# RWKV scan: preparation and closing in steps of 512 tokens instead of 128, the decays of a pair of heads made among the fill

### What is the reference?

```python
decay = jnp.exp(-DECAY_SCALE * sigmoid(w0 + jnp.tanh(dw) @ w_up))
a = sigmoid(a0 + da @ a_up)
g = sigmoid(dg) @ g_up
kk = heads(k * k_k)
kk = kk / jnp.maximum(jnp.sqrt(jnp.sum(kk * kk, -1, keepdims=True)), 1e-12)
k = k * (1.0 + (a - 1.0) * k_a)
def step(S, inp):
    sa = jnp.einsum('bhvk,bhk->bhv', S, kk_t)
    S = S * w_t - sa[..., None] * (kk_t * a_t) + v_t[..., None] * k_t
    return S, jnp.einsum('bhvk,bhk->bhv', S, r_t)
s_last, o = lax.scan(step, s0, xs)
on = (o - mean(o)) * lax.rsqrt(var(o) + GN_EPS) * lnx_w + lnx_b
out = (on + sum(r * k * r_k) * v) * g
```

### What was edited?

Preparation and closing work on halves of a pair (512 tokens, four tiles): 8 of each instead of 32. Preparation of a half starts 12 slots ahead of its first tile and takes 10 slots; closing has ten named steps, in the slots 7 to 11 and 19 to 23 (slot 0 is the one after the half's four tiles have all begun their 7 slots), and for the last half in the ten slots from 7 on. The logarithms and the exponentials of both stand in the same two slots. The decays of pairs 1 to 3 are made by six single matmuls and sigmoids each, put into the fill. The keys scaled by a chunk's last decay (KB) are no longer made: the state is multiplied by that decay after the update (WC). The scaled r is written over r, the outputs go directly to the mixed rows instead of a small buffer.

```diff
+HW = 4 * P
+N_HALF, HALF_SLOTS, PREP_LEAD, N_PREP = N_PAIR * TP // HW, 4 * TILE_LAG, 12, 10
+POST = dict(zip((7, 8, 9, 10, 11, 19, 20, 21, 22, 23),
+                ("mean", "center", "square", "var", "spread", "log", "exp", "norm", "gate", "out")))
+POST_LAST = dict(enumerate(POST.values(), 7))
-SAMPLE_FIRST, SAMPLE_STEPS = (N_PAIR - 1) * TILE_LAG * N_TILE + 2, 26
+SAMPLE_FIRST, SAMPLE_STEPS = (N_PAIR - 1) * TILE_LAG * N_TILE + 8, 26
 def slots():
-    for s in range(-TILE_LAG, TILE_LAG * (N_ALL - 1) + N_STAGE + N_POST):
+    for s in range(-PREP_LEAD, HALF_SLOTS * N_HALF + max(POST_LAST) + 1):
...
-        prep = (n + 1, i) if n + 1 < N_ALL else None
-        g, t = divmod(s - N_STAGE, TILE_LAG)
-        post = (g, t) if 0 <= g < N_ALL and t < N_POST else None
+        h, r = divmod(s + PREP_LEAD, HALF_SLOTS)
+        prep = (h, r) if h < N_HALF and r < N_PREP else None
+        h, t = divmod(s - HALF_SLOTS, HALF_SLOTS)
+        name = (POST_LAST if h == N_HALF - 1 else POST).get(t)
+        post = (h, name) if h >= 0 and name else None
 def fill_plan():
...
-        first, last = (period * j if j else -TILE_LAG), period * (j + 1) - 2 * ADA_PAIR - 1
+        first, last = (period * j if j else -PREP_LEAD), period * (j + 1) - 2 * ADA_PAIR - 1
+        steps[6 * KT:6 * KT] = [("lwa", j + 1, n, 0) for n in range(6)]
 def sets_before_scan():
-    yield from (("z", 0), ("z", 1), ("z", 2), ("lw", 0), ("la", 0), ("z", 3), ("lw", 1), ("la", 1), ("z", 4))
-    for j in range(2, N_PAIR):
-        yield from (("lw", j), ("la", j))
+    yield from (("z", 0), ("z", 1), ("z", 2), ("lw", 0), ("la", 0), ("z", 3), ("z", 4))
 # TensorE, fill
+                elif kind == "lwa":
+                    rows, (t0, t1) = slice(64 * (n // 3), 64 * (n // 3) + 64), CHUNKS[n % 3]
+                    pe.wait_ge(*when(*unit_free(BEFORE[unit])))
+                    mm(banks[:, bank, 0:t1 - t0], m.lorw[rows, 0, x * P:x * P + P], m.lora[rows, t0:t1])                         .then_inc(*sig("pe", ("lwa_done", x, n)))
 # ScalarE, fill
+                elif kind == "lwa":
+                    (t0, t1), bank = CHUNKS[n % 3], BANK["lwa", x, n]
+                    if n == 0 and x >= 2:
+                        ac.wait_ge(*when("prep_done", 2 * (x - 2) + 1))
+                    ac.wait_ge(*when("lwa_done", x, n))
+                    act(m.LWA[:, x % 2, n // 3, t0:t1], banks[:, bank, 0:t1 - t0], ACT.Sigmoid, ("lwa_made", x, n),
+                        bias=vec(("rwkv_w0", "rwkv_a0")[n // 3], x))
 # TensorE, the sums (mean, var, gate, kk, bonus): 512 columns and the whole bank each
+    def sums(lhs, rhs, step):
+        mm(around, lhs, rhs).then_inc(*sig("pe", step))
 # VectorE, the state
-        stt(m.S1, m.S, m.E1[:, g % 3, ch, C64:C64 + 1], D, ALU.mult, ALU.add)
+        WC = m.WC[:, h % 2, 2 * (g % 4) + ch:2 * (g % 4) + ch + 1]
+        tt(m.S1, m.S, D, ALU.add)
+        ts(m.S1, m.S1, WC, ALU.mult)
         ve.wait_ge(*when("state_new", g, ch))
-            tt(m.S, m.S1, banks[:, bank, C64:P], ALU.add, ("state", j, q + 1))
+            stt(m.S, banks[:, bank, C64:P], WC, m.S1, ALU.mult, ALU.add, ("state", j, q + 1))
 # VectorE, preparation (now 512 columns each)
     if r == 0:
-        do(m.nc_vector.tensor_tensor_scan(m.Lc, m.rowm, m.LWA[:, 0, j, cols], 0.0, M, ALU.add), ("prep_lc", g))
+        do(m.nc_vector.tensor_tensor_scan(m.Lc, m.rowm, LW, 0.0, M, ALU.add), ("prep_lc", h))
     elif r == 1:
+        tt(KA[:, 0, :], m.Am, Zk, M)
     elif r == 2:
+        ts(m.RN, around, KK_MIN, ALU.max, steps=[("kk_clamped", h)])
+        stt(m.RK, Zr, m.vec("rwkv_r_k", j), KA[:, 0, :], M, M, ("rk_ready", h))
+    elif r == 3:
+        tt(chunks(Zr), chunks(Zr), m.E1[:, :, 1:C64 + 1], M)
+        cp(m.WC[:, h % 2, :].unsqueeze(2), m.E1[:, :, C64:C64 + 1])
     elif r == 5:
-        tt(KA, KA, mid(m.E2, 2), M)
-        tt(KB.rearrange("p i (c t) -> p i c t", c=2), KA.rearrange("p i (c t) -> p i c t", c=2),
-           E1[:, :, C64:C64 + 1].unsqueeze(1).to_broadcast([P, 2, 2, C64]), M, ("prep_done", g))
+        tt(m.BON[:, h % 2, :], around, Zv, M, ("bon", h))
+    elif r == 6:
+        stt(m.RN, Zk, m.vec("rwkv_k_k", j), m.RN, M, M)
+    elif r == 7:
+        tt(KA[:, 1, :], m.RN, LA, M)
+        tt(chunks(KR0), chunks(m.RN), m.E1[:, :, 0:C64], M)
+    elif r == 8:
+        tt(KA[:, 0, :], KA[:, 0, :], m.E2, M)
+    elif r == 9:
+        tt(KA[:, 1, :], KA[:, 1, :], m.E2, M, ("prep_done", h))
 # ScalarE, preparation and closing (the shared slot of roots is gone)
-            if s % TILE_LAG == 3:
-                scalar_rwkv_roots(ac, led, m, act, prep[0] if prep else None, post[0] if post else None)
+    elif r == 3:
+        ac.wait_ge(*when("kk_clamped", h))
+        act(m.RN, m.RN, ACT.Ln, scale=KK_SCALE)
+    elif r == 4:
+        act(m.RN, m.RN, ACT.Exp, ("kk_norm", h), scale=-0.5, bias=m.eps[:, 2:3])
...
+    elif name == "log":
+        ac.wait_ge(*when("var_read", h))
         act(m.RV, m.RV, ACT.Ln)
+    elif name == "exp":
+        act(m.RV, m.RV, ACT.Exp, ("gn_std", h), scale=-0.5)
```

More of the change, by code:

```diff
@@ L346, in fill_plan, with fill_unit @@
     return plan
+def fill_unit(kind, x, n):
+    return (kind, x, n) if kind in ("z", "lwa") else ("ada", x)
 def fill_banks():
@@ L353, in fill_banks @@
         for kind, x, n, k in PLAN[s]:
-            unit = ("z", x, n) if kind == "z" else ("ada", x)
+            unit = fill_unit(kind, x, n)
             if unit in bank:
@@ L369, in unit_free @@
         return ("mod_biased", ADA_FIRST - 1)
-    return ("z_copied", unit[1], unit[2]) if unit[0] == "z" else ("mod_biased", unit[1])
+    return ("mod_biased", unit[1]) if unit[0] == "ada" else ("z_copied" if unit[0] == "z" else "lwa_made", unit[1], unit[2])
 def place(g):
@@ L376, in place, with half_place @@
     return j, k, slice(k * P, k * P + P)
+def half_place(h):
+    j, half = divmod(h, 2)
+    return j, half, slice(half * HW, half * HW + HW)
 def sets_before_scan():
-    yield from (("z", 0), ("z", 1), ("z", 2), ("lw", 0), ("la", 0), ("z", 3), ("lw", 1), ("la", 1), ("z", 4))
-    for j in range(2, N_PAIR):
-        yield from (("lw", j), ("la", j))
+    yield from (("z", 0), ("z", 1), ("z", 2), ("lw", 0), ("la", 0), ("z", 3), ("z", 4))
 class Memory:
@@ L460, in __init__ @@
         self.lorw = r.take(2, 512)
+        self.kr_at = r.at
+        self.KR0 = r.take(2, HW)
+        self.z_at = r.at
         self.Z = r.take(2, 3, T)
@@ L467, in __init__ @@
         self.G4 = r.take(2, 2, 4, C64)
[L468 to L473, removed]
+        self.KA = r.take(2, 2, HW)
+        self.SQ = self.RK = r.take(HW)
+        self.few_pw, self.few_ff = r.take(2, N16, parts=N16), r.take(2, N16, parts=N16)
+        r = Region(self.xbuf, KT * T)
+        self.Lc = self.E2 = r.take(HW)
+        self.E1 = r.take(8, C64 + 1)
+        self.Am, self.RN, self.SQo, self.RV = (r.take(HW) for _ in range(4))
+        self.BON = r.take(2, HW)
+        assert r.at <= 4 * T
+        r.at = 4 * T
+        self.LWA = r.take(2, 2, T)
         r = Region(self.mbuf[:, 4 * T:8 * T], 4 * T)
@@ L482, in __init__ @@
         self.few_e1 = r.take(N_PAIR, TS + 1)
-        self.RN, self.KN, self.SQo, self.RV = (r.take(P) for _ in range(4))
+        self.rowm = r.take(HW)
         assert r.at <= 3072
@@ L486, in __init__ @@
         self.G3 = r.take(2, 2, 3, C64)
+        self.few_l, self.WC = r.take(2, N_PAIR, TS), r.take(2, 8)
         self.few_kr, self.few_ka, self.few_kb = (r.take(2, N16) for _ in range(3))
@@ L583, in zbuf, with kr @@
         return self.Z[:, 1, n, :] if n < 2 else self.Z[:, j % 2, i, :]
+    def kr(self, g, rows, ch):
+        j, k = divmod(g, N_TILE)
+        first = self.kr_at + g // 4 % 2 * HW + k % 4 * P + ch * C64
+        step = self.z_at + j % 2 * 3 * T + k * P + ch * C64 - first
+        return self.work[rows, first:first + 2 * step].rearrange("p (i s) -> p i s", i=2)[:, :, 0:C64]
     def vec(self, name, i=0):
@@ L1007, in _ @@
                     tensor_rwkv_stage(pe, led, m, mm, tr, *tile)
-            tensor_rwkv_around(pe, led, m, mm, s % TILE_LAG, prep, post)
+            tensor_rwkv_around(pe, led, m, mm, prep, post)
             if step is not None:
@@ L1204, in tensor_rwkv_stage @@
     a, b, c = 4, 2 * p, 2 * p + 1
-    FF, FT, PW, TM, XY, KR, KA, KB = m.FF, m.FT, m.PW, m.TM, m.XY, m.KR[:, g % 3, :, :], m.KA[:, p, :, :], m.KB[:, p, :, :]
+    FF, FT, PW, TM, XY, KA, KR0 = m.FF, m.FT, m.PW, m.TM, m.XY, m.KA[:, g // 4 % 2, :, :], m.KR0[:, g // 4 % 2, :]
+    own = slice(g % 4 * P, g % 4 * P + P)
     A_KK, A_RK, D_T, A_RB = range(4)
@@ L1216, in tensor_rwkv_stage @@
             pe.wait_ge(*when("rw_free", g - 2))
-        pe.wait_ge(*when("prep_done", g))
+        pe.wait_ge(*when("prep_done", g // 4))
         for i in range(3):
             for h, ch in units:
-                full, hs, cs = (b, c)[h], HALF[h], HALF[ch]
+                full, hs, cs = (b, c)[h], HALF[h], slice(own.start + ch * C64, own.start + ch * C64 + C64)
                 if i < 2:
```

(155 more changed lines are left out.)

40 lines of the change are left out of this document (7 added, 33 removed).

### What does the profiler show before the change?

The page is one execution under the profiler, slowest core; times in us unless marked ns, Lnnn a source line. Parts: engine busy times, 40 slices in busy tenths (PEclk is TensorE's granted clock), DMA queues, the critical chain, the costliest instruction groups (busy, mean ns, idle before and its releaser), DMA issues.

```text
span 2692.9 us, 46861 instructions; the slowest of 8 cores (2679.4 to 2692.9 us)
## 1 busy us (share of the span) xinstructions
PE 2296.2 (85%) x19789; PEld 1987.9 (74%) x19789; DVE 1266.8 (47%) x2571; ACT 823.6 (31%) x1542; POOL 70.9 (3%) x128
## 2 busy tenths in 40 slices
PE   3888888888777797768979999999999799967696
PEld 2555565555565686656979999999999799846596
DVE  2215555555565347873354545454545740153311
ACT  3434444444545421213152121111111521142101
POOL 1000000000000210000000000000000000013000
PEclk8888878889767797988989999999999899987798
DMA  7310120200323212002201111111110010214594
GB/s 229 96 32 2 33 87 15 75 33 17 116 75 97 63 35 80 1 32 74 68 16 48 61 34 47 48 48 48 43 53 32 32 48 26 70 71 161 192 276 139
DMA packets 150293, 185.17 MB, mean 69 GB/s; under 512 B 4426, under 2 KB 138961, under 8 KB 149828
## 3 DMA queue, kind: packets, MB, share of 16 engines
q1 hardware_dynamic: 142568, 161.54, 19.0%
q0 software_dynamic: 6624, 19.99, 2.3%
q10 hardware_dynamic: 892, 0.65, 0.1%
HBM read 176.01 MB, written 6.14 MB: 68 GB/s over the span
## 4 chain that ended last, share of the span: by engine, by line
PE 50%; DVE 9%; ACT 3%; DMA 2%; issue 2%; POOL 0%; DVEq 0%; ACTq 0%; POOLq 0%
PE banks L800 49%; DVE x_buffer L1665 3%; PE banks L804 2%; DVE mix_buffer L1659 1%; DVE w_lo L1659 1%; DVE work L1659 1%; DVE h_buffer L1659 1%; DVE mix_buffer L2434 1%; DMA weight_ring<-in_diff_w_qkv 1%; ACT work L2537 1%; ACT h_buffer L2537 1%; DMA weight_ring<-in_w_up 0%; DMA weight_ring<-in_w_ada 0%; DVE h_buffer L1665 0%; ACT work L2540 0%
## 5 line engine op out<-in xcount | busy, mean ns | idle before, releaser
L1665 DVE SCALAR_TENSOR_TENSOR x_buffer<-banks,modT,x_buffer 128x684 f32<-128x684 f32 (+2 forms) x408 | 234.5, 575 | 135.8 <-PE banks L800 124.3
L1659 DVE TENSOR_TENSOR work<-work 128x128 f32<-128x128 f32 (+6 forms) x247 | 133.8, 542 | 282.6 <-ACT work L2537 275.4
L800 PE MATMUL banks<-h_hi,w_hi 128*128 128x342 f32 (+1 forms) x1152 | 246.6, 322 | 22.5 <-DVE h_lo L1659 19.7
L800 PE MATMUL banks<-h_buffer,weight_ring 128*128 128x342 f32 (+1 forms) x672 | 253.0, 512 | 9.3 <-ACT h_buffer L2537 7.4
L800 PE MATMUL banks<-work 64*64 64x64 f32 (+7 forms) x3192 | 216.0, 276 | 37.0 <-DVE work L1659 20.8
L800 PE MATMUL banks<-h_lo,w_hi 128*128 128x342 f32 (+1 forms) x1152 | 245.9, 322 | 0.0
L800 PE MATMUL banks<-h_hi,w_lo 128*128 128x342 f32 (+1 forms) x1152 | 245.9, 322 | 0.0
L800 PEld LDWEIGHTS banks<-work 64*64 64x64 f32 (+4 forms) x3192 | 161.4, 157 | 88.2 <-issue 29.5
L800 PEld LDWEIGHTS banks<-h_hi,w_hi 128*128 128x128 f32 x1152 | 195.3, 190 | 25.7 <-issue 25.7
L800 PEld LDWEIGHTS banks<-h_hi,w_lo 128*128 128x128 f32 x1152 | 195.6, 190 | 0.0
L800 PEld LDWEIGHTS banks<-h_lo,w_hi 128*128 128x128 f32 x1152 | 195.4, 190 | 0.0
(11 more groups left out here) (280 smaller groups left out, 3747.8 us busy)
## 6 DMA issues: line engine op xcount, KB each, us to landing
weight_ring<-in_w_ada SPq DMA_DIRECT2D x48, 1024.0 KB, 5.3
weight_ring<-in_w_up SPq DMA_DIRECT2D x32, 1024.0 KB, 5.4
weight_ring<-in_w_down SPq DMA_DIRECT2D x32, 1024.0 KB, 6.0
weight_ring<-in_diff_w_qkv SPq DMA_DIRECT2D x12, 1024.0 KB, 4.9
weight_ring<-in_w_out SPq DMA_DIRECT2D x8, 1024.0 KB, 7.7
weight_ring<-in_w_in_ab SPq DMA_DIRECT2D x12, 512.0 KB, 5.6
x_spill<-x_buffer SPq DMA_DIRECT2D x1, 4112.0 KB, 23.5
x_buffer<-x_spill SPq DMA_DIRECT2D x1, 4112.0 KB, 15.1
```

The costliest lines, as they stand in the source:

```text
L800: return nc.tensor.matmul(out, lhsT, rhs, start=start, stop=stop)
L1659: do(v.tensor_tensor(out, x, y, op), *steps)
L1665: do(v.scalar_tensor_tensor(out=out, in0=x, scalar=s, in1=y, op0=o1, op1=o2), *steps)
```

### What were the times without the change?

| | before |
|---|---|
| median of 3 runs | 2699.14 us (2695.5 to 2700.37) |
| the profiled execution, its own time / span of the slowest core | 2694.72 us / 2692.9 us |
| TensorE busy | 2296.2 us (85%), 19789 matmuls |
| VectorE busy | 1266.8 us (47%), 2571 instructions |
| ScalarE busy | 823.6 us (31%), 1542 instructions |
| table loads of ScalarE | 93, 119.3 us, 1283 ns each |
| granted TensorE clock, whole span | 0.902 |

### What did the forecast say?

The prediction took TensorE's instruction stream, with stages waiting for in-order VectorE and ScalarE copies, to bound the scan; -110 + 40 + 12 - 8 + 8 - 30 = -88 us gave 2611 us, range 2572 to 2650.

### What happened to the run time?

Change in run time: -4.7%.

The changed kernel takes 0.9525 of the time of the kernel before (95% interval 0.9501 to 0.9549), which is 128 us less than its 2697.3 us; its undisturbed executions took 2565.1 to 2570.5 us.

The account below looks back on a forecast made before the run.

Parts of the forecast that it names:

- The stall of the table loads: In the scan, two ScalarE table loads and four activations a tile delay the next stage's copies by some 4 us.
- all 110 us of those waits: TensorE's three large waits in the scan, 3.4 us a tile over 32 tiles, forecast as saved: -110 us.
- the 40 us of stall that were left: Stall remaining in the scan from wide operations and root slots, 5 us per half: +40 us.
- the rival of 1 us a step: Wide operations, about 17 slots a half, each delay the next stage 1 us: 136 us lost, 2737 us; chance of slower 0.04.
- Clock: In the scan, fewer pauses raise TensorE's granted clock from 0.87, giving back about 1 us a tile: -30 us.
- Ahead of the scan: Decays moved into the fill, 18 activations fewer before the scan: -8 us.
- The lead and the serial tail: Longer lead and serial tail of the changed kernel cost +8 us.
- The decays made among the fill: Decays in the scan's fill bring sigmoid tables and bank waits: +12 us.
- DMA: DMA share of 0.04 in the stretch from 942 to 1010 us holds nothing back.

### Why was the prediction right in its direction and wrong in its size?

The measured gain was 128 us (ratio 0.9525, 0.9501 to 0.9549); 88 us were forecast, and the 2565 to 2570.5 us lie just under the range that began at 2572.

**The main cause** has two parts of the same kind, and both stood between a stage's matmuls and the copies that the next stage waits for. One is ScalarE's table loads: with logarithms and exponentials of 512 tokens of preparation and closing made together, the scan holds 26 loads instead of 66. The other is the fixed cost of VectorE's short instructions: one instruction of 512 columns takes 692 ns where four of 128 took 1168, and VectorE is busy 320 us in the scan instead of 383. With 42 loads put back alone the changed kernel was 51 us longer; with VectorE's instructions cut into 128 columns again, 80 us; with both, 114 us, and the scan took 681 us against 686 in the kernel before and 580 in the changed one. From the other side, the kernel before without 62 of its loads was 90 us shorter, and with VectorE's instructions cut to a quarter of their columns, which takes 55 us of busy time from it, 29 us.

**The stall of the table loads.** The prediction read it rightly: two loads of 1.28 us and four activations a tile, and 3.4 us a tile in TensorE's three largest waits. The step that failed is that all 110 us of those waits were put on the loads, and that VectorE's short instructions were given no cost. Of the 79 us of waits in 500 us from which the 110 were worked out, 38.3 and 16.7 us ended with an instruction of VectorE, though VectorE had in part waited for the norms itself. With 62 of 66 loads taken out of the kernel before, TensorE's idle time fell by 43 us and its busy time by 44, at a clock of 0.92 instead of 0.84, 90 us in all. After that TensorE still waited 41.3 us in 600 us for one of VectorE's copies (49.0 us in the 686 us of the scan before), which stands behind the short instructions of preparation. The Trainium skill, "ScalarE activation tables: per-element evaluation and per-set limits", section "What a function is on this engine", puts 1283 ns between two functions of different sets; the loads in both traces took that in the mean.

**VectorE's wide instructions** were counted only as a cost, in the 40 us of stall that were left and in the rival of 1 us a step. Their durations were at hand, 292 and 692 ns, and say that the same columns cost 40% less time; the sum had no term for it. How large it is depends on where it is measured: 38 us of the gain are left when 62 loads are taken out of the kernel before, some 70 us when only the 40 loads that the change removed are counted by share (an estimate, 128 less 58), and 80 us when the short instructions were put back by themselves, in bunches.

**The sum by place** shows where the missing 40 us went. Waits: forecast -110 + 40 + 12 = -58 us, measured -60 us of idle TensorE in the scan (129 to 69 us). That hit is luck: too much was put on the loads, nothing on the short instructions, and the errors cancel. Clock: forecast -30, and TensorE's busy time fell by 47 us. Busy time times mean clock falls only from 469 to 460 us, so some 38 of the 47 are the clock, by estimate. Ahead of the scan, forecast -8, the first tile starts 14 us earlier (7 to 18 us core by core), although its lead grew by five slots. The lead and the serial tail were forecast at +8 us: from the last tile on it took 31.2 us instead of 32.8, with one pair of table loads there instead of two. So 17 us are missing in the clock and the columns, 16 outside the scan, 2 in the waits. The sum of the measured parts is 123 us.

**The decays made among the fill** were forecast at +12 us, with 8 us back ahead of the scan. Left out of the fill they gave 26 us, and left out ahead of the scan in the kernel before the first tile came 16 us earlier (the latter against another kernel on the same chip, 10 to 25 us core by core, and no interval of the whole time). So both were sized at half or less, and the move by itself gained nothing and may have lost some microseconds. The six sigmoids of a pair bring two table loads, one to their table and one back (49 loads in the whole changed kernel, 43 without them), and a matmul waits for the sigmoid that frees its bank. The 1.26 us of load ahead of a sigmoid stand in the chain of a tile that took 24.3 us.

**The rival**, wide instructions that delay each stage by 1 us for 2737 us, did not come. The change has such steps in at most 15 slots of a half, not 17. A tile of the changed kernel with seven wide steps of preparation and closing and a pair of table loads took 17.65 us, with TensorE busy for 17.3 of them, against 16.8 us for a tile without. Some wide steps do stall: a tile that held such steps and decays in its fill took 24.3 us, and 22.2 us when the decays were left out of the fill.

**DMA** held nothing back, as forecast: its share rose from 0.18 to 0.22 in the scan with nearly the same bytes, 185 MB in the whole kernel, and none of TensorE's waits in the scan ends with a DMA in either trace.

Open is how much of the clock each part brought: with loads and short instructions both put back TensorE's idle time rose by 50 us, the sum of the 21 and 22 us of each alone and some more, but its busy time by 51 us, no more than with the short instructions alone. Open too is how much of the 80 us of short instructions is due to their standing in bunches, as no run spread them, and whether the 90 and 29 us taken from the kernel before grow when both are taken at once; with the loads counted by share the two come to 87 us only. VectorE's wait for a load's result costs little by itself: 9 us in the time, with overlapping intervals, and 3 us of idle TensorE.

### What carries over to other kernels?

Where engines work in slots, count for each slot what stands in order ahead of the copy that the next matmul needs, on both helper engines, and price instructions by fixed part and columns: work off the chain, batched to 512 columns, takes 40% less of VectorE here, and one pair of table loads serves four tiles. Loads and wide steps cost next to nothing in some tiles here and over 2 us a pair in others, so look in the trace for the slots in which TensorE has no gap, and put them there. Work that was moved into the fill because it looked free (here sigmoids of another table, each freeing a bank) should be priced by a run without it.

### What did the runs show of the hardware?

- The same pair of table loads cost nothing in one place and 5 us in another: two tiles with a pair each took 16.89 and 16.82 us, against 16.85 and 16.82 without, while the second tile of the scan took 20.0 us against 15.0, and 22 pairs cost 51 us in all.
- Short gaps cost TensorE twice. With VectorE's instructions cut in four TensorE's idle time rose by 22 us, but its busy time by 51 us with the same matmuls, as the mean granted clock fell from 0.90 to 0.81, more of the stretch being spent at 1.2 GHz. With the table loads put back as well, idle time rose by 50 us, and the busy time still by 51 at the same clock of 0.81.
- A logarithm followed by an exponential took two table loads in every trace. The Trainium skill, "ScalarE: Activation LUTs", section "Table sets: the hidden batching unit", tells of a set that holds both functions; that it would have served here was not tried.
